# A fused trunk step: windowed attention in steps of two heads, and the pieces of a neighbouring norm moved apart

**Trace summary.** The page is one execution under the profiler, slowest core; times in us unless marked ns, Lnnn a source line. Parts: engine busy times, 40 slices in busy tenths (PEclk is TensorE's granted clock), DMA queues, the critical chain, the costliest instruction groups (busy, mean ns, idle before and its releaser), DMA issues.

```text
span 2040.6 us, 35881 instructions
## 1 busy us (share of the span) xinstructions
PE 1893.6 (93%) x14484; PEld 1746.3 (86%) x14484; DVE 971.0 (48%) x1618; ACT 855.1 (42%) x1516; POOL 87.1 (4%) x126
## 2 busy tenths in 40 slices
PE   4999999998888999999999878999899999999997
PEld 3999777776788999999999766677798999999997
DVE  4433344445745555235556634334446553255555
ACT  4445322224755444114445633444454442144453
POOL 0000333330000000000000000000000000000000
PEclk8999999899989999999999989999999999999999
DMA  7222444442020222222225210001111222222243
GB/s 269 63 64 87 162 164 167 161 161 87 2 66 21 72 72 84 71 59 75 72 82 152 64 32 24 21 23 39 54 39 52 72 76 72 69 72 72 84 128 109
DMA packets 236541, 169.09 MB, mean 83 GB/s; under 512 B 20010, under 2 KB 228108, under 8 KB 230156
## 3 DMA queue, kind: packets, MB, share of 16 engines
q1 hardware_dynamic: 236428, 167.49, 26.6%
HBM read 164.03 MB, written 3.44 MB: 82 GB/s over the span
## 4 chain that ended last, share of the span: by engine, by line
PE 83%; DVE 6%; ACT 5%; issue 2%; POOL 2%; DMA 0%; SPq 0%; ACTq 0%; DVEq 0%; POOLq 0%
PE ps L1953 48%; PE ps L2029 12%; PE ps L1986 5%; PE ps L2279 3%; PE ps L2129 2%; PE ps L2134 2%; PE ps L2535 2%; PE ps L2536 2%; POOL level_b L724 1%; ACT c_probs L1289 1%; DVE c_small L1921 1%; PE ps L2414 1%; PE ps L2564 1%; PE ps L2391 1%; PE ps L2023 1%
## 5 line engine op out<-in xcount | busy, mean ns | idle before, releaser
L776 ACT ACTIVATE w_hi<-w_raw 128x1024 fp32r<-128x1024 f32 (+2 forms) x189 | 202.2, 1071 | 610.3 <-PE ps L1953 504.3
L1325 DVE TENSOR_TENSOR w_lo<-w_raw,w_hi 128x1024 fp32r<-128x1024 f32 (+4 forms) x193 | 238.8, 1239 | 413.0 <-ACT w_hi L776 412.6
L1953 PE MATMUL ps<-h_hi,w_hi 128*128 128x322 f32 x1744 | 404.2, 313 | 15.6 <-DVE w_lo L1325 9.6
L1953 PE MATMUL ps<-h_lo,w_hi 128*128 128x322 f32 x1744 | 403.0, 312 | 0.0
L1953 PE MATMUL ps<-h_hi,w_lo 128*128 128x322 f32 x1744 | 400.5, 311 | 0.0
L1953 PEld LDWEIGHTS ps<-h_hi,w_hi 128*128 128x128 f32 x1744 | 294.7, 189 | 17.8 <-DVE w_lo L1325 12.3
L1953 PEld LDWEIGHTS ps<-h_hi,w_lo 128*128 128x128 f32 x1744 | 295.9, 190 | 0.0
L1953 PEld LDWEIGHTS ps<-h_lo,w_hi 128*128 128x128 f32 x1744 | 295.9, 189 | 0.0
L2029 PE MATMUL ps<-g_hi,w_hi 128*128 128x322 f32 x352 | 111.9, 318 | 5.5 <-DVE w_lo L1325 5.5
L2029 PE MATMUL ps<-g_hi,w_lo 128*128 128x322 f32 x352 | 110.4, 314 | 0.0
L2029 PE MATMUL ps<-g_lo,w_hi 128*128 128x322 f32 x352 | 110.3, 313 | 0.0
(11 more groups left out here) (368 smaller groups left out, 3446.4 us busy)
## 6 DMA issues: line engine op xcount, KB each, us to landing
w_raw<-in_ffn_w_up SPq DMA_DIRECT2D x88, 512.0 KB, 3.7
w_mod_raw<-in_w_mod SPq DMA_DIRECT2D x40, 1024.0 KB, 4.9
w_raw<-in_ffn_w_down SPq DMA_DIRECT2D x48, 704.0 KB, 4.3
w_raw<-in_ev_w_in SPq DMA_DIRECT2D x18, 512.0 KB, 3.6
w_mod_first<-in_w_mod SPq DMA_DIRECT2D x8, 1024.0 KB, 15.6
w_raw<-in_ev_w_out SPq DMA_DIRECT2D x8, 512.0 KB, 4.4
w_raw<-in_od_w_out SPq DMA_DIRECT2D x8, 512.0 KB, 4.0
w_raw<-in_od_w_in SPq DMA_DIRECT2D x5, 512.0 KB, 3.8
```

The source lines that it names most:

```text
L776: act.activation(WH[slot][:, 0:k, :], RAW[slot][:, 0:k, :], ACT.Copy).then_inc(w_hi, 1)
L1325: dve.tensor_tensor(WL[slot][:, 0:k, :], RAW[slot][:, 0:k, :], WH[slot][:, 0:k, :].bitcast(F32), ALU.subtract).then_inc(w_lo, 1)
L1953: last = pe.matmul(out, w_of(k, wi), x_of(k, xi, i), start=(k == 0 and p == 0), stop=(k == ks - 1 and p == 2))
```

**Old kernel.**

| what | value |
|---|---|
| time, median of 3 runs (lowest to highest) | 2039.64 us (2037.66 to 2042.91) |
| the profiled execution's own time, and its span | 2042.37 us, 2040.6 us |
| mean granted TensorE clock | 0.971 |
| TensorE busy with matmuls over the span | 1893.6 us (93%) |
| VectorE, ScalarE busy | 971.0 us (48%), 855.1 us (42%) |
| 487 to 578 us, the attention units: TensorE, VectorE, ScalarE busy | 76.75, 65.21, 64.66 us of 91.00 |
| granted clock from 490 to 570 us, from 570 to 580 us | 1.00, 0.63 |

**Reference program.**

```python
def softmax_sink(s, sink, groups, rep):
    ...
    sk = sink.astype(jnp.float32).reshape(groups, rep, 1, 1)
    m = jnp.maximum(jnp.max(s, axis=-1, keepdims=True), sk)
    e = jnp.exp(s - m)
    return e / (jnp.sum(e, axis=-1, keepdims=True) + jnp.exp(sk - m))

def even_mixer(h, w_in, conv_w, a_log, dt_bias, sink, out_norm, w_out, ctx):
    ...
        oa = window_ctx_attention(apply_rope(qa, cos, sin), apply_rope(ka, cos, sin), va,
                                  k_ctx, v_ctx, sink, scale)
        ob, _, _ = delta_bidir(qb, kb, vb, g, beta, s0_f, s0_b)
    ...
    ob = rmsnorm(ob, out_norm) * jax.nn.silu(gate_b.reshape(bsz, seq, B_HEADS, B_DV))
    out = jnp.concatenate([oa.reshape(bsz, seq, A_Q), ob.reshape(bsz, seq, B_VW)], axis=-1) @ w_out
    return out, new_ctx
```

**Modification.** Twenty steps p take the place of the forty units u. A step is a pair of heads: one transpose phase and one copy from PSUM for both, one value phase for both, and one scaling of 128x128. The transposed probabilities get two buffers for pairs; the two PSUM banks for transposes hold one pair. Square, row sums, logarithm and so on of the norm stand at new offsets, and the preparation of the output projection and the gains is gathered in steps 1 and 2.

```diff
-    ON_AT = [4 + 8 * h for h in range(B_HEADS)]
+    ON_AT = [2 + 8 * h for h in range(B_HEADS)]
...
+    def att_copy_a(act, p):
+        c0, c1 = att_local(ALLP[p][0])
+        act.wait_ge(S("a_turned"), p + 1)
+        if p >= 2:
+            act.wait_ge(S("a_pv"), p - 1)
+        src = PS[:, 1024:2048].rearrange("p (g c) -> p g c", g=2)
+        act.activation(PT2[p % 2][:, :, c0:c1], src[:, :, c0:c1], ACT.Copy).then_inc(S("a_pt"), 1)
...
-                    h = on_head(u, 2 + 2 * hf)
+                    h = on_head(u, 4 + 4 * hf)
-                    h = on_head(u, 3 + 2 * hf)
+                    h = on_head(u, 5 + 4 * hf)
-                h = on_head(u, 8)
+                h = on_head(u, 12)
...
+            for p, (t, c) in enumerate(ALLP):
                 c0, c1 = att_local(t)
+                act.wait_ge(S("a_max"), 2 * p + 1)
+                if p:
+                    act.wait_ge(S("a_turned"), p)
+                for s in range(2):
+                    u = 2 * p + s
+                    act.activation(PR[s][:, c0:c1], SM[s][:, c0:c1], ACT.Exp, bias=ASM[:, 64 + u:65 + u],
+                                   scale=A_HD ** -0.5, accum_out=ASM[:, 128 + u:129 + u]).then_inc(S("a_exp"), 1)
+                act.wait_ge(S("a_max"), 2 * p + 2)
+                act.activation(ASM[:, 192 + 2 * p:194 + 2 * p], ASM[:, 192 + 2 * p:194 + 2 * p], ACT.Exp).then_inc(S("a_sink"), 1)
+                if p:
+                    att_copy_a(act, p - 1)
+                if p == 1:
+                    act.wait_ge(S("mod_done"), KD + MPARTS)
+                    hi(N0_EVEN_OUT)
+                    hi(N0_EVEN_OUT + 1)
+                on_step(2 * p)
+                on_step(2 * p + 1)
+                if p % 4 == 1 and t != ATT[0]:
+                    att_out(ATT.index(t) - 1, "oa_hi")
...
-                h = on_head(u, 6)
+                h = on_head(u, 10)
-                h = on_head(u, 7)
+                h = on_head(u, 11)
-                h = on_head(u, 9)
+                h = on_head(u, 13)
...
+            for p, (t, c) in enumerate(ALLP):
                 c0, c1 = att_local(t)
+                dve.wait_ge(S("a_scores"), p + 1)
+                for s in range(2):
+                    u, h = 2 * p + s, c + 4 * s
+                    if p:
+                        dve.wait_ge(S("a_exp"), u - 1)
+                    dve.tensor_tensor_reduce(SM[s][:, c0:c1], ...
+                u = 2 * p
+                dve.wait_ge(S("a_rowmax"), u + 2)
+                dve.tensor_scalar(ASM[:, 64 + u:66 + u], ASM[:, u:u + 2], -A_HD ** -0.5, None, ALU.mult).then_inc(S("a_max"), 1)
+                dve.wait_ge(S("a_max"), 2 * p + 1)
+                dve.tensor_tensor(ASM[:, 192 + u:194 + u], ASM[:, 64 + u:66 + u],
+                                  SNK[:, :].rearrange("p (g c) -> p c g", g=2)[:, c], ALU.add).then_inc(S("a_max"), 1)
+                if p >= 2:
+                    att_scale(p - 2)
+                if p % 4 == 2 and t != ATT[0]:
                     att_lo(ATT.index(t) - 1)
+                if p == 0:
                     mod_rows(MROUNDS - 1)
+                if p == 1:
                     mod_out(MROUNDS - 1)
+                    w_rest(N0_EVEN_OUT)
+                    w_rest(N0_EVEN_OUT + 1)
+                if p == 2:
+                    for i in range(1, 8):
+                        gains(i // 4, i // 2 % 2, 1 + i % 2)
                 on_step(u)
+                on_step(u + 1)
...
+            def att_turn(p):
+                t, _ = ALLP[p]
+                if p:
+                    pe.wait_ge(S("a_pt"), p)
+                for s in range(2):
+                    pe.wait_ge(S("a_exp"), 2 * p + s + 1)
+                    for c, _ in att_tiles(t):
+                        last = turn(PS[:, 1024 + 512 * s + c:1024 + 512 * s + c + P], PR[s][:, c:c + P])
                 last.then_inc(S("a_turned"), 1)
...
             def att_out(i):
-                pe.wait_ge(S("oa_scaled"), 8 * (i + 1))
+                pe.wait_ge(S("oa_scaled"), 4 * (i + 1))
...
-            for u in range(len(ALLU) + 2):
-                if u < len(ALLU) and u % 2 == 0:
-                    att_scores(u)
-                if 1 <= u <= len(ALLU):
-                    att_turn(u - 1)
-                if u >= 2:
-                    att_values(u - 2)
-                if u == 1:
+            for p in range(NP + 2):
+                if p < NP:
+                    att_scores(p)
+                if 1 <= p <= NP:
+                    att_turn(p - 1)
+                if p >= 2:
+                    att_values(p - 2)
+                if p == 0:
                     mod_turn(MROUNDS + 1, MROW, 7)
-                on_stat(u)
-                if u % 8 == 3 and u > 8:
-                    att_out(u // 8 - 1)
+                on_stat(2 * p)
+                on_stat(2 * p + 1)
+                if p % 4 == 1 and 4 < p < NP:
+                    att_out(p // 4 - 1)
```

More of the change, by code:

```diff
@@ L299, in build @@
     PR = [place(f"probs{s}", [512], R_F + 2048 + 512 * s) for s in range(2)]
-    PT = [place(f"probs_t{s}", [512], R_F + 3072 + 512 * s) for s in range(2)]
+    PT2 = [place(f"probs_t{s}", [2, 512], o) for s, o in enumerate((R_F + 3072, R_T + 1152))]
     ASM = place("attn_small", [256], R_F + 4096)
@@ L486, in abv @@
         return ABC[:, :].rearrange("p (t d k h) -> p t d k h", d=2, k=2, h=4)[:, :, :, kind, :]
[L488 to L492, removed]
-        if u >= 2:
-            act.wait_ge(S("a_pv"), u - 1)
-        act.activation(PT[u % 2][:, c0:c1], PS[:, 1024 + 512 * (u % 2) + c0:1024 + 512 * (u % 2) + c1], ACT.Copy
-                       ).then_inc(S("a_pt"), 1)
+    ALLP = ALLU[0::2]
+    NP = len(ALLP)
+    def att_copy_a(act, p):
[5 more added lines that the diff above has]
+        act.activation(PT2[p % 2][:, :, c0:c1], src[:, :, c0:c1], ACT.Copy).then_inc(S("a_pt"), 1)
     H0, HP0 = KD, KD // 2
@@ L1073, in att_out @@
                 act.activation(Hh[:, 0:4, TILES[t]:TILES[t] + P], q4(bank(6)), ACT.Copy).then_inc(S(sem), 1)
-            for u, (t, h) in enumerate(ALLU):
-                s = u % 2
+            for p, (t, c) in enumerate(ALLP):
                 c0, c1 = att_local(t)
[L1078 to L1093, removed]
+                act.wait_ge(S("a_max"), 2 * p + 1)
[16 more added lines that the diff above has]
+                if p % 4 == 1 and t != ATT[0]:
                     att_out(ATT.index(t) - 1, "oa_hi")
-            att_copy_a(act, len(ALLU) - 1)
+            att_copy_a(act, NP - 1)
             att_out(NT - 1, "oa_hi")
@@ L1721, in rope, with att_scale @@
                 return dve.tensor_tensor(dst, dst, ROT[:, :], ALU.add)
-            def att_scale(u):
-                t, h = ALLU[u]
+            def att_scale(p):
+                t, c = ALLP[p]
                 i = ATT.index(t)
[L1727 to L1731, removed]
+                u = 2 * p
+                dve.wait_ge(S("a_sink"), p + 1)
+                step(dve.tensor_tensor(ASM[:, u:u + 2], ASM[:, 128 + u:130 + u], ASM[:, 192 + u:194 + u], ALU.add))
+                step(dve.reciprocal(ASM[:, u:u + 2], ASM[:, u:u + 2]))
+                dve.wait_ge(S("a_pv"), p + 1)
+                if p % 4 == 0 and i >= 2:
                     dve.wait_ge(S("oa_turned"), i - 1)
-                q0 = (4 + u % 2) * 512 + 64 * h
-                dve.tensor_scalar(OA[i % 2][:, 64 * h:64 * h + 64], PS[:, q0:q0 + 64], ASM[:, u:u + 1], None, ALU.mult
-                                  ).then_inc(S("oa_scaled"), 1)
+                out = OA[i % 2][:, :].rearrange("p (g c d) -> p c g d", g=2, d=A_HD)[:, c]
+                dve.tensor_tensor(out, bank(4 + p % 2, P).rearrange("p (g d) -> p g d", g=2),
+                                  ASM[:, u:u + 2].unsqueeze(2).broadcast_to([P, 2, A_HD]), ALU.mult).then_inc(S("oa_scaled"), 1)
             def att_lo(i):
@@ L1741, in att_lo @@
                                   Hh[:, 0:4, TILES[t]:TILES[t] + P].bitcast(F32), ALU.subtract).then_inc(S("oa_lo"), 1)
-            for u, (t, h) in enumerate(ALLU):
-                s = u % 2
+            for p, (t, c) in enumerate(ALLP):
                 c0, c1 = att_local(t)
[L1746 to L1756, removed]
+                dve.wait_ge(S("a_scores"), p + 1)
[3 more added lines that the diff above has]
+                        dve.wait_ge(S("a_exp"), u - 1)
+                    dve.tensor_tensor_reduce(SM[s][:, c0:c1], PS[:, 512 * s + c0:512 * s + c1],
+                                             CT[:, C_AMASK:C_AMASK + 4, :].rearrange("p a b -> p (a b)")[:, c0:c1],
+                                             1.0, SNK8[:, h:h + 1], ALU.add, ALU.max, ASM[:, u:u + 1]).then_inc(S("a_rowmax"), 1)
+                u = 2 * p
+                dve.wait_ge(S("a_rowmax"), u + 2)
[6 more added lines that the diff above has]
+                if p % 4 == 2 and t != ATT[0]:
@@ L1757, in _ @@
                     att_lo(ATT.index(t) - 1)
-                if u == 0:
+                if p == 0:
                     mod_rows(MROUNDS - 1)
```

(41 more changed lines are left out.)

**Forecast.** The prediction took TensorE to bound the attention units. Gains of 7.1 us (5.6 and 1.5) against losses of 8.5 us (3.5, 3.6 and 1.4) made it 1.4 us slower: 2041 us, range 2033 to 2049.

**Effect.** New time over old: 1.0062, so slower.

The changed kernel takes 2052.24 us (median of 8 runs, 2044.38 to 2058.97), the kernel before 2039.00 us in 8 runs beside it: a ratio of 1.0062, with a 95% interval of 1.0039 to 1.0085. It is slower by some 13 us. The forecast was 2041 us with 2033 to 2049.

What follows compares the result with a forecast made beforehand.

Steps and rivals of the forecast that it cites:

- TensorE sets the pace: In the attention units, TensorE was taken as the limit: busy for 76.75 of 91.00 us, most of the rest one wait.
- the wait of 0.47 us ahead of every second transposition: Every second unit's transposes wait for the exponential; removing 0.47 us for each of 12 pairs was to win 5.6 us.
- fewer broken runs of matmuls: On TensorE in the attention loop, matmuls following each other with fewer breaks were estimated to win 1.5 us.
- The small term: Transposes of a finished tile directly follow its last scaling: about 0.45 us, three times, 1.4 us lost.
- what the side work gives back: Losses from side work: 3.5 us in the first tile and 3.6 us in steps 6, 10 and 14.
- main term: Steps 6, 10, 14: VectorE's attention low part and two norm multiplications, 2.4 us, 1.2 reaching TensorE each time, 3.6 in all.
- left the last tile about as it was: The last, narrow tile, said to be paced by VectorE's extras, was to stay about the same.
- The first tile was taken for 3.5 us: Step 1's gathered high and low parts and a pipeline one step deeper: 3.5 us more idle TensorE time.
- The strongest way to the other side: The deeper pipeline hides VectorE's three heavy steps and the first tile almost wholly; only about 2 us come back: 2034.5 us.

**Why the prediction was wrong.**

It forecast 2041 us, within 0.3% of before, with 2049 us as the upper end; the kernel took 2052.24 us, 0.62% slower.

What held: that TensorE sets the pace, and that the wait of 0.47 us ahead of every second transposition would go. The two-head loop by itself was to win 7.1 us, 5.6 us from that wait and 1.5 us from fewer broken runs of matmuls. With all side work taken apart the same loop ran in 2027.90 us, a ratio of 0.9954 to the kernel before: 9.4 us. No row stood behind the 1.5 us, and it was too small: in the traces of these two kernels TensorE is busy for 69.79 instead of 78.17 us with the same 640 matmuls (mean clock 0.97 and 0.96), and waits for 10.81 instead of 15.71 us. The small term was right in its size and wrong in its effect: the transposes of a finished tile wait exactly 0.45 us for the last scaling, but five times and not three, 2.3 us, and the kernel before stood for 3.2 us in five waits for a scaling of its own, all in the last tile.

What failed is the step that sized what the side work gives back. Its main term was "of these 2.4 us I expect 1.2 to reach TensorE, 3.6 us in all", for three steps in which VectorE does the attention's low part and two multiplications of the norm; the runs showed 16 us for the norm's pieces and this low part together. The main cause of the measured outcome is there: the norm's pieces and the attention's low part stand in VectorE's and ScalarE's queues so that the next masks, and through them the exponentials, the copy and TensorE's transposes, come late. With these pieces alone taken apart into different steps, the kernel went from 2052.24 to 2035.86 us, level with before. The sum had four faults in it.

- A wait was left out. The low part of the norm stands in the same step as the high part that it needs, and ScalarE has the high part behind a copy and a logarithm. VectorE stood there for 2.84 us in one step and 9.3 us in all, with the next masks behind it. With the low part alone a step later the kernel took 2043.52 us. The wait is not the cause by itself: with the norm's pieces apart but these two parts in one step, where VectorE waited for 4.2 us in all, the kernel took 2034.78 us. The norm's other pieces are a step or more apart from what they need of another engine; this pair, at the offsets 12 and 13, is not, and the sum was made without reading these two against each other.
- A heavy step was left out. The sum had steps 6, 10 and 14 and left the last tile about as it was. The same three pieces stand in step 18 too, where the masks came 1.83 us after their scores and TensorE stood for 2.44 us. The last tile took 25.0 us instead of 17.4, half of what the stage lost, with the clock at 0.51 from 566 to 593 us; with the norm's pieces apart it took 16.6 us.
- The waits were taken at face value, and the clock was put at nothing. In the trace of the changed kernel TensorE's idle time in the stage is only 3.0 us more than before (15.71 to 18.70 us), but it was busy 12.1 us longer with the same 640 matmuls, since its granted clock was 0.50 to 0.62 in long stretches. With 87 needless matmuls put into the longest waits, which made no transposition come earlier, the kernel took 2043.21 us, 9 us less, and the mean clock of the whole execution was 0.970 to 0.976 instead of 0.959 to 0.968. That is still 15 us above the 2027.90 us with all side work apart: even if some of this is the needless matmuls' own time, the waits themselves were sized too small as well.
- The first tile was taken for 3.5 us. With everything else apart, its heap of high parts, low parts and gains made the difference of 2027.90 and 2035.86 us, 8 us, and the clock fell there too (0.83 from 490 to 510 us).

In all, the side work was to give back 7.1 us (3.5 for the first tile, 3.6 for the heavy steps) and gave back 24 us (2052.24 less 2027.90). The first tile's heap alone costs 8 us and the norm's pieces alone 18 us (2046.24 less 2027.90); these two terms add up to about the whole.

The strongest way to the other side was named as a deeper pipeline that hides all this, with 2034.5 us. It does not hide it; the time for that way was reached only when the pieces were moved.

**What to carry to other kernels.**

When work is regrouped into larger steps, the side work that was hung between the small steps is regrouped too: write down, for every engine, which piece of a step stands ahead of the next step's first instruction, and whether what it needs is made in the same step by another engine, behind that engine's own main work. In a loop that TensorE fills to nine tenths, look at the longest waits and the granted clock behind each, and not only at their sum, since a wait may be paid a second time through the clock. A busy share that stays high at half the number of matmuls is the sign of it.

**What the runs showed of the hardware.**

The granted clock fell to half after waits that were all under 1.5 us: between 507 and 542 us of the changed kernel the longest were 1.27, 1.49 and 1.48 us, TensorE was busy for 30.86 of 36.00 us from 507 to 543 us, and from 543 to 559 us the clock was 0.50, with 15.55 of 16.00 us busy:

```profile
507.00:543.00 36.00, 30.86 (x300) 27.61 (x298) 21.04 (x70) 24.00 (x56) 0.00 (x0) 0.99 0.01 2
543.00:559.00 16.00, 15.55 (x79) 13.71 (x77) 5.97 (x24) 6.94 (x18) 0.00 (x0) 0.50 0.00 1
```

The Trainium skill, "TensorE: Matmul & The Clock Gate", section "A second HAM failure mode: psum-queue depth-cycling", describes a kernel whose clock goes up and down since TensorE idles briefly and often between groups of matmuls. This trace agrees in so far as the clock fell after waits of 1.5 us at most; that such waits come often is not enough, since the kernel before stood for ScalarE's exponentials 16 times between 486 and 581 us, 10.2 us in all, and its clock was 1.00 from 490 to 570 us. The clock of the changed kernel came back at about 560 us, in a stretch with no wait, and stayed down for some 16 us although TensorE was nearly always busy.

Which wait brings the clock down stays open. In the kernel before two waits of over a microsecond in the first tile left it at 1.00:

```profile
489.22 0.55 PE L2129 MATMUL ps<-consts,probs 128*128 128x128 f32 x3 [1.65 <-ACT probs L1082]
...
497.44 0.55 PE L2129 MATMUL ps<-consts,probs 128*128 128x128 f32 x3 [1.17 <-ACT probs L1082]
```

In the changed kernel those of 1.27 and 1.49 us at 521 and 527 us did not, and that of 1.48 us at 542 us did; with the first tile's pieces apart, waits of 1.59, 1.56, 1.48 and 1.24 us passed and the clock fell after one of 1.84 us. The changed kernel's times spread over 14 us (2044.38 to 2058.97), those with all side work apart over 6.5 us (2024.86 to 2031.35); the kernel before, in eight runs beside the changed one, spread over 12 us, so the spread alone doesn't show it.
